# Constant multiplies in three pauses of TensorE, and parameter rows issued from ScalarE's queue

**Profile.** The page is one execution under the profiler, slowest core; times in us unless marked ns, Lnnn a source line. Parts: engine busy times, 40 slices in busy tenths (PEclk is TensorE's granted clock), DMA queues, the critical chain, the costliest instruction groups (busy, mean ns, idle before and its releaser), DMA issues.

```text
span 1310.2 us, 16350 instructions
## 1 busy us (share of the span) xinstructions
PE 1218.4 (93%) x6344; PEld 837.4 (64%) x6344; DVE 727.1 (55%) x1358; ACT 463.3 (35%) x741; POOL 28.9 (2%) x61
## 2 busy tenths in 40 slices
PE   5998999999898999999987997699999999999996
PEld 4997888876675777888865965544445444444442
DVE  4786877786647668777867997421222221221222
ACT  5444444444545644444454425211111111111112
POOL 0000000000000000000000300000000000000000
PEclk9999999999997999999998998799999999999999
DMA  8367777652430187666544464979999999999994
GB/s 284 133 222 291 257 257 257 256 193 97 181 133 1 65 328 267 248 247 244 203 141 134 135 201 149 409 309 413 423 429 431 427 429 427 429 428 430 428 428 166
DMA packets 120060, 358.09 MB, mean 273 GB/s; under 512 B 8666, under 2 KB 67731, under 8 KB 104626
## 3 DMA queue, kind: packets, MB, share of 16 engines
q1 hardware_dynamic: 113650, 331.91, 65.4%
q0 software_dynamic: 6336, 25.17, 4.8%
HBM read 352.58 MB, written 1.05 MB: 270 GB/s over the span
## 4 chain that ended last, share of the span: by engine, by line
PE 80%; DVE 12%; ACT 3%; DMA 3%; issue 1%; SPq 0%; DVEq 0%; ACTq 0%
PE ps L2692 16%; PE ps L419 14%; PE ps L421 14%; PE ps L420 14%; PE ps L2723 8%; PE ps L2681 4%; DVE xn L2293 3%; DMA second_expert<-in_moe_w_up 2%; DVE w_lo L393 2%; PE ps L2737 1%; PE ps L1020 1%; PE ps L2738 1%; PE ps L891 1%; PE ps L1627 1%; DMA rows_a<-in_ev_w_conv 1%
## 5 line engine op out<-in xcount | busy, mean ns | idle before, releaser
L393 DVE TENSOR_TENSOR w_lo<-dense_weights,w_hi 128x1024 fp32r<-128x1024 f32 (+1 forms) x228 | 273.1, 1211 | 103.0 <-ACT w_hi L388 102.3
L388 ACT CAST w_hi<-dense_weights 128x1024 fp32r<-128x1024 f32 (+1 forms) x228 | 235.2, 1043 | 256.5 <-PE ps L421 227.2
L419 PE MATMUL ps<-w_hi,xT_lo 128*128 128x512 f32 (+1 forms) x608 | 244.2, 402 | 19.9 <-DVE xT_lo L2340 5.2
L421 PE MATMUL ps<-w_hi,xT_hi 128*128 128x512 f32 (+1 forms) x608 | 238.0, 391 | 0.0
L420 PE MATMUL ps<-w_lo,xT_hi 128*128 128x512 f32 (+1 forms) x608 | 237.7, 391 | 0.0
L419 PEld LDWEIGHTS ps<-w_hi,xT_lo 128*128 128x128 f32 x608 | 116.1, 191 | 48.6 <-issue 15.7
L421 PEld LDWEIGHTS ps<-w_hi,xT_hi 128*128 128x128 f32 x608 | 115.8, 190 | 24.3
L420 PEld LDWEIGHTS ps<-w_lo,xT_hi 128*128 128x128 f32 x608 | 116.1, 191 | 23.4 <-issue 0.7
L2830 DVE TENSOR_TENSOR hnT<-ps,g_bc 128x512 f32<-128x512 f32 x32 | 22.1, 692 | 157.2 <-PE ps L2723 157.2
L2839 DVE SCALAR_TENSOR_TENSOR cmask<-g_v,ps 128x256 f32<-128x256 f32 x32 | 13.5, 422 | 166.6 <-ACT g_v L2781 166.6
L2781 ACT ACTIVATE g_v<-ps 128x256 f32<-128x256 f32 x32 | 12.3, 385 | 206.1 <-PE ps L2692 206.1
(11 more groups left out here) (405 smaller groups left out, 1716.9 us busy)
## 6 DMA issues: line engine op xcount, KB each, us to landing
ada_w<-in_ada_w POOLq DMA_DIRECT2D x12, 2048.0 KB, 11.9
dense_weights<-in_w_gate SPq DMA_DIRECT2D x22, 1024.0 KB, 7.1
dense_weights<-in_w_up SPq DMA_DIRECT2D x22, 1024.0 KB, 9.3
dense_weights<-in_w_down SPq DMA_DIRECT2D x22, 1024.0 KB, 5.0
dense_weights<-in_moe_w_gate SPq DMA_DIRECT2D x11, 2048.0 KB, 18.3
dense_weights<-in_moe_w_up SPq DMA_DIRECT2D x11, 2048.0 KB, 23.0
second_expert<-in_moe_w_gate SPq DMA_DIRECT2D x11, 2048.0 KB, 17.0
second_expert<-in_moe_w_up SPq DMA_DIRECT2D x11, 2048.0 KB, 21.5
```

Source lines behind the costliest of these rows:

```text
L388: act.copy(split_view(w_hi, name, i, j), piece(name, i, j)).then_inc(hi_ready, 1)
L393: dve.tensor_tensor(split_view(w_lo, name, i, j), piece(name, i, j), split_view(w_hi, name, i, j).bitcast(F32), ALU.subtract).then_inc(pie ...
L419: pe.matmul(out, left[1], right[0], start=start, stop=False)
L421: return pe.matmul(out, left[0], right[0], start=False, stop=stop)
```

**Timings so far.**

| what | before |
|---|---|
| time, median of 3 | 1310.18 us |
| time of the profiled execution | 1311.96 us |
| its span in the profile | 1310.2 us |
| TensorE busy | 1218.4 us (93%) |
| VectorE, ScalarE busy | 727.1 us (55%), 463.3 us (35%) |
| chain that ended last | TensorE 80%, VectorE 12%, ScalarE 3%, DMA 3% |
| mean granted TensorE clock | 0.977 |
| row transfers issued by SyncE | 12, from 2.2 us to 7.1 us |
| first weight block | issued at 1.74 us; 10.3 us to landing (median of the five) |
| last matmul before the first shifted norm | 703.3 us; granted clock 0.67 in 706 to 708 us, 0.50 in 708 to 716, 0.77 in 716 to 718 |
| last matmul before the second shifted norm | 823.1 us; granted clock 0.53 in 826 to 828 us, 0.50 in 828 to 832, 0.76 in 832 to 834 |
| routing, last transpose | 839.2 us; granted clock 0.80 in 842 to 844 us, 0.50 in 844 to 850, 0.99 in 850 to 852 |
| eight multiplies 128x512 f32 (L1020) in a row | 3.59 us |
| DMA share | 0.99 in 840 to 850 us, 0.42 in 850 to 860, 0.87 in 860 to 870, 0.98 to 1.01 in the stretches from 870 to 1290 |

**Task.**

```python
h = x
for layer in range(2):
    h = h + mixer(rmsnorm(h, g_mix[layer]))          # even: gated conv + spatial gating; odd: attention + mLSTM
    h = h + swiglu(rmsnorm(h, g_ffn[layer]), w_gate[layer], w_up[layer], w_down[layer])
    gate = sigmoid(rmsnorm(h, g_ple[layer]) @ w_ple_gate[layer])
    h = h + gate * (p[layer] @ w_ple_proj[layer])

sh1, sc1, g1, sh2, sc2, g2 = split(silu(c) @ ada_w + ada_b, 6)
n = rmsnorm_2(h, norm_mix_g) * (1 + sc1) + sh1       # first shifted norm
h = h + g1 * conformer_conv(n, ...)                  # in, 31-tap depthwise conv, layernorm, silu, out
n = rmsnorm_2(h, norm_ffn_g) * (1 + sc2) + sh2       # second shifted norm
# routing: best of 4 groups, the best 2 of its 8 experts, a gate for each
h = h + g2 * hier_moe(n, ...)                        # 32 experts, each swiglu with hidden width 512
return rmsnorm_2(h, final_g)
```

**Modification.** A helper `stay_busy` makes TensorE multiply the constant tile `ones` by the parameter tile `g_v` into a PSUM bank that nothing reads. It is called with six multiplies at the end of the second embedding gate (ahead of the first shifted norm), with five after the convolution module's output product (ahead of the second), and with three in the routing, ahead of the wait for the chosen experts. Beside this the twelve transfers of `rows_a` are issued by ScalarE, first of all its work, and no longer by SyncE between the first two weight blocks; and of the setup transposes the last goes to bank 0 and not to bank 4, so that TensorE waits for ScalarE's copies only where it reuses their banks.

```diff
+        def stay_busy(pe, bank, times):
+
+            for _ in range(times):
+                pe.matmul(ps[:, bank, :], ones[:], g_v[:], start=True, stop=True)
...
                 for i, c in enumerate(starts):
-                    if name == "ev_in" and i == 1:
-                        setup.load_rows(sp)
                     n = width(name, i)
...
             # PleStage.pe
                 tokens_by_columns(pe, self.name, 1, (4, 5), rest=lambda: up(1))
+                if self.following is not None:
+                    stay_busy(pe, 3, 6)
...
-            def load_rows(self, sp):
+            def load_rows(self, act):
                 for dst, src in self.rows(ROWS_A, rows_a):
-                    sp.dma_start(dst, src).then_inc(self.rows_landed, 16)
+                    act.dma_start(dst, src).then_inc(self.rows_landed, 16)
...
             # SetupStage.act_rest
                 act.wait_ge(self.turned, 6)
-                act.copy(pT[:, 1], ps[:, 4, :].rearrange("p (c s) -> p c s", c=2)).then_inc(self.copied, 1)
+                act.copy(pT[:, 1], ps[:, 0, :].rearrange("p (c s) -> p c s", c=2)).then_inc(self.copied, 1)
...
             # SetupStage.pe_rest
-                pe.wait_ge(self.copied, 1)
-                turn_p(1, 4)
-                pe.wait_ge(self.copied, 5)
+                pe.wait_ge(even.v_copied, 1)
+                turn_p(1, 0)
+                pe.wait_ge(self.copied, 2)
...
             # EvenStage.pe
                 for i in range(3):
-                    if i == 2:
+                    if i == 1:
+                        pe.wait_ge(setup.copied, 4)
+                    elif i == 2:
                         pe.wait_ge(self.v_copied, 1)
+                        pe.wait_ge(setup.copied, 5)
...
             # ConformerStage.pe
                     tokens_by_columns(pe, "conv_out", i, (2 + 2 * i, 3 + 2 * i), chunks=self.lo)
+                stay_busy(pe, 7, 5)
...
             # RouteStage.pe
+                stay_busy(pe, 2, 3)
                 pe.wait_ge(self.steps, self.CHOSEN)
...
         @block.scalar
         def _(act):
+            setup.load_rows(act)
             norms[0].act(act, ("ev_in", 0), setup.act_columns)
```

**Outcome.** The kernel needs nearly the same time, 0.25% less.

The changed kernel takes 1307.44 us (median of 9 executions, 1305.8 to 1312.4); the kernel before, run beside it, takes 1312.68 us (median of 9, 1309.5 to 1314.2). The ratio is 0.9975, with a 95% interval of 0.9963 to 0.9987: about 3.3 us faster, 1.7 to 4.8. Single executions spread over 5 us before and 7 us after, and the mean granted clock varies among the nine after (0.987 to 0.985 for the five fastest, 0.982 for the slowest), so two profiles can differ by a microsecond or two without any cause in the code. The profiled execution after took 1307.44 us, its span is 1305.6 us; the one before took 1311.96 us, its span is 1310.2 us.

A forecast was written before the change was run, and what follows sets the result against it. TensorE was taken to bound the kernel nearly everywhere (93% busy), so its idle or half-clock time counts. From 1310.2 us, 3.6 for the head and 1.0 for the pauses gave 1305.6 us, range 1302.3 to 1308.6.

The forecast's parts named there:

- The experts pass the lead on: In the experts: DMA engines are full but idle about 7 us at 850 to 870 us, so an earlier start still counts.
- The head, said to be worth 3.6 us: At the kernel's start: earlier parameter rows (2.8 us) and a removed wait for ScalarE's copies (0.8 us) save 3.6 us.
- 2.8 us for the rows: Head: rows issued from ScalarE make norm and parameter columns ready near 11.9 us, the weight block allowing 12.0; 2.8 us earlier.
- 0.8 us for a wait behind the setup transposes: Head: TensorE's 0.7 us wait for ScalarE's copies goes with the other bank and later waits, counted as 0.8 us.
- The way to the other side: Head and pauses: slow ScalarE issues and late table load, norm only at 15 us, longer half-clock stretch: 1312 us; slower 0.04.
- The added multiplies, said to last 0.43 us each: Norm pauses: six multiplies fill 2.6 of 7.1 us, five fill 2.2 of 6.4 us, leaving 4.5 and 4.2 us idle.
- That the clock would fall in both norms: Pauses at both shifted norms: the clock still falls, only later, for almost no gain.
- the clock falls 2.7 to 4 us after the last multiply: Pauses: today's clock falls 2.7 to 4 us after the last matmul, within the 4.5 and 4.2 us left idle.
- That the pauses bring little (1.0 us): Both norm pauses and the routing: added multiplies save 1.0 us for all three and delay nothing.
- That the clock might hold in the routing: Routing: three multiplies leave 2.6 of 3.9 us idle; the clock may hold, saving up to 2.5 us in gather and counts.

**Why the direction and the range were right, and which steps of the sum were wrong.**

The prediction said 1305.6 us, 4.6 us under the 1310.2 us it started from: 3.6 us from the head and 1.0 us from the pauses. The change measured 1307.44 us, in the range given, and is faster by 3.3 us (ratio 0.9975, interval 0.9963 to 0.9987). The kernel before, in nine executions beside it, had a median of 1312.68 us; the start from the median of three was low within a spread of 5 us. That the time came so near was in part luck, as the errors of the sum have opposite signs. In the two profiles the span fell by 4.6 us, just as forecast, but made up otherwise, with less from the head and more from the norms: 2.8 us in the head, 0.2 us in the same code behind it, 0.4 us at the first shifted norm, 1.5 us at the second, 0.3 us lost in the routing. The experts pass the lead on, as the prediction had said: from their first product to the last multiply it takes 447.0 us before and 446.9 us after.

**Main cause.** The largest part is the earlier head. TensorE's columns of the first mixer begin at 40.96 us and not at 43.77, 2.8 us earlier. With the head alone changed, this lead was 2.6 us at 41 us, 2.6 us at 827 us and still 2.4 us at the last products; timed, that kernel had a ratio of 0.9988 (0.9977 to 1.0000). The smaller part is the clock that the added multiplies hold at the two shifted norms: alone they had a ratio of 0.9989 (0.9978 to 1.0001). The product of the two ratios is 0.9977, close to the 0.9975 measured for both; as timed, they can't rank the parts, and it is the traces that show where each one arises. These have a spread of their own: in two profiles with the head of before the columns begin at 43.77 and 42.99 us, in six with the new head at 40.74 to 41.21 us, so that the lead is 1.8 to 3.0 us, by the pair.

**The head, said to be worth 3.6 us: right in mechanism, too large.** The sum had 2.8 us for the rows and 0.8 us for a wait behind the setup transposes, and the step that failed is the first: the rows brought 2.0 us. The norm was ready at 12.0 us as forecast (11.9), since ScalarE issued its twelve transfers from 0.8 to 5.7 us and loaded its table after them, and the first multiply came 2.9 us earlier (15.37 against 18.30 us). The way to the other side that the prediction named, a norm ready only at 15 us, came half true: the table load did move behind the issues, from 0.80 to 5.71 us, but it took 1.28 us and the norm was in time. The first multiplies then, however, ran at half clock: they started every 0.43 us until 17.2 us and every 0.23 us from there on, while in the profile before they were at full clock from the first one at 18.3 us. The setup transposes came 2.0 us earlier (38.17 against 40.16 us), not 2.8. The wait of 0.7 us for ScalarE's copies was gone as forecast, which brought the columns to 2.8 us. The two terms could not both have been had in full, either: when TensorE was kept busy from 2.3 us on, the slow start was gone and the setup transposes began at 37.36 us, but the columns still began at 40.95 us, after a new wait of 0.72 us for ScalarE's copies. So even with TensorE at full clock ScalarE's copies would have held the columns back. The Trainium skill, "TensorE: Matmul & The Clock Gate", section "What's actually happening", says that the throttled clock is the default and activity releases it; this head agrees, with 0.43 us per multiply against 0.23 us after the same code had TensorE busy beforehand.

**The added multiplies, said to last 0.43 us each: wrong by a factor of two.** The prediction went by a row of eight instructions that took 3.59 us, and the code writes these as four multiplies. In the trace each f32 multiply of 512 columns is two instructions of 0.44 us, so six of them fill 5.3 us of the first pause and not 2.6, and leave 2.0 us idle and not 4.5. Beside this, the Trainium skill, "FP8 and Floating Point Precision", section "TensorE Precision Notes", counts four passes through the array for true FP32; four times 512 columns at 2.4 GHz are 0.85 us (an estimate from that page), and the trace's 0.88 us agrees.

**That the clock would fall in both norms: wrong, mainly because of that length.** It held at the first norm, 1.97 us for the 16 transposes and not 3.68. With multiplies of half the width, which last what the prediction had reckoned, 4.5 and 4.2 us stayed idle and the transposes took 3.4 and 3.6 us, so for the length it assumed the forecast was right. But its premise, that the clock falls 2.7 to 4 us after the last multiply, was too long as well: at the second norm the clock fell 2.0 us after it in two kernels, when 2.06 us were left idle.

**That the pauses bring little (1.0 us): nearly right, for another reason.** At the first norm the clock held in all four profiled kernels with multiplies of full width, and it was worth 0.4 us each time: from the start of the transposes to the first product it took 3.51 us against 3.88 us before. What follows the transposes is made by ScalarE and VectorE, 1.36 us for each pair of chunks, and TensorE now waits there. The waits of TensorE between 700 and 860 us, in the changed kernel:

```profile
PE ps L829 <- ACT xn L730: 4.0, 2, 2.1
PE ps L419 <- DVE xT_lo L804: 2.6, 4, 1.5
```

The kernel before waited 13.5 us in two pauses for the scaled tokens and 0.6 us for the split ones: most of what the filled pause no longer shows as idle was filled with work of no use, and a part came back as the second line. At the second norm the held clock is worth 1.5 us (1.90 us from the transposes to the routing product, 3.42 us before), as TensorE bounds the work there, but it held in one of three profiles with five multiplies; in the other two the transposes took 3.6 us after the same 2.06 us idle. With seven multiplies, 0.34 us idle, it held in the one profile taken.

**That the clock might hold in the routing: wrong for the gather.** The place counts became 0.9 us shorter, but the clock fell behind them and the gather took 6.61 us and not 5.33, so that from the start of the counts to the first product of the experts it took 10.65 us against 10.33 before. In another kernel with the same three multiplies it was 9.47 us, as there the clock fell only 0.9 us into the gather. Even with the pause filled but for 0.49 us the gather took 6.67 us, and the whole 10.70 us. What makes the clock fall there wasn't isolated: ten short multiplies and 1.5 us of idle time lie between the filled pause and the gather.

**Where the gained clock went.** In the kernel with the multiplies alone, the mean granted clock over the timed executions rose from 0.978 to 0.9855. Twice that difference times the 1310 us, some 20 us (an estimate), is the time no longer spent at half clock, and the multiplies took off about 1.4 us (-0.1 to 2.9). In the profile before, 7.8 us of the half clock (from 706.7 to 710.8 and from 826.1 to 829.8 us) lay in pauses in which TensorE had nothing to do, and work at half clock ahead of ScalarE's and VectorE's steps gave back only 0.4 us at the first norm.

**What to carry to other kernels.**

Read how many instructions of the trace one line of the code makes before a duration is divided: an f32 multiply is two here, and that error turned the forecast of the clock at the first norm around. A pause filled with useless multiplies pays only where TensorE itself bounds the work behind the pause (1.5 us at the second norm, 0.4 us at the first, nothing sure in the routing), so look at the first wait after it. Two gains at one place add up only if no third engine waits just behind both. Where a first transfer holds up the chain at the head, an idle engine's queue can take it over, but count what that engine then does later, and which wait takes its place.

**What the runs showed of the hardware.**

- The same five multiplies and the same idle time, 2.06 us, ahead of the same 16 transposes had the clock at full speed in one kernel and at half in two others (1.97 against 3.60 and 3.62 us). In these two the granted clock fell 2.0 to 2.1 us after the last multiply; in the kernel before it fell 3.0, 2.7 and 4.0 us after it in the three pauses. The Trainium skill, "TensorE: Matmul & The Clock Gate", section "What's actually happening", says that the gate's window runs freely and isn't restarted with a kernel; the spread agrees with that, but no run here shows where a window lay.
- The clock also fell while TensorE worked: with three multiplies in the routing and the head of before, 0.9 us into the gather (granted clock 1.00 from 843.0 to 843.5 us, 0.81 in the next half, 0.50 after it), behind ten multiplies of 32 columns and 1.48 us of idle time.
- The same code from the first mixer's columns to the first shifted norm took 664.6 to 667.1 us in the eight profiles.
- The granted clock of the profile reads 1.00 in 14 to 18 us of the changed kernel, while the multiplies there start at the 0.43 us of half speed: ahead of the first recorded change of the clock the column can't be trusted, and the starts of the instructions can.
- Twelve small transfers behind a 2 MB block on the same queue had the last one land 7.5 us after its issue began (6.78 to 14.29 us); in another profile with that order it took 6.7 us (6.60 to 13.28 us). From the other queue it took 5.0 us (5.37 to 10.33 us), and 4.8 to 5.3 us in five other profiles.
